# PEER gathers straight from the two expert tables, two slots behind one wait, in place of a joined copy of the tables

**Profiler page.** The page is one execution under the profiler, slowest core; times in us unless marked ns, Lnnn a source line. Parts: engine busy times, 40 slices in busy tenths (PEclk is TensorE's granted clock), DMA queues, the critical chain, the costliest instruction groups (busy, mean ns, idle before and its releaser), DMA issues. The chain is left out here.

```text
span 3419.1 us, 41254 instructions
## 1 busy us (share of the span) xinstructions
PE 2701.8 (79%) x15753; PEld 2241.9 (66%) x15753; DVE 2011.6 (59%) x3632; ACT 1185.8 (35%) x2151; POOL 840.8 (25%) x813
## 2 busy tenths in 40 slices
PE   6999768885555555555556679889999999899998
PEld 5887656674555545455545567667888777778886
DVE  3223574668766855784455545457875465678753
ACT  2111411345555555565556531242220102421201
POOL 0112442245444444444444412001000000110000
PEclk9999988997777787777777879989999999999999
DMA  8999979989999999999999952202333231023322
GB/s 284 300 297 281 289 245 280 292 318 419 421 421 421 420 421 421 416 416 421 421 420 418 421 210 92 68 1 92 96 94 93 80 117 56 7 87 98 97 88 80
DMA packets 158521, 848.26 MB, mean 248 GB/s; under 512 B 15824, under 2 KB 16080, under 8 KB 94736
## 3 DMA queue, kind: packets, MB, share of 16 engines
q0 software_dynamic: 113280, 680.83, 52.7%
q1 hardware_dynamic: 45072, 165.12, 14.5%
HBM read 841.70 MB, written 136.31 MB: 286 GB/s over the span
## 5 line engine op out<-in xcount | busy, mean ns | idle before, releaser
L195 PE MATMUL PS<-AR_r,RHI 128*128 128x512 f32 (+2 forms) x1912 | 753.9, 394 | 33.6 <-DVE RING_r L1638 7.1
L197 PE MATMUL PS<-AR_r,RING_r 128*128 128x512 f32 (+2 forms) x1912 | 748.5, 391 | 0.0
L944 PE MATMUL PS<-IDN,HL 128*128 128x128 f32 x2688 | 477.7, 347 | 340.2 <-ACT HL L1458 340.2
L1847 DVE SCALAR_TENSOR_TENSOR AR<-AR 128x1024 f32<-128x1024 f32 x410 | 501.5, 1224 | 398.7 <-DMA AR<-peer_uv,XC 358.3
L944 PEld LDWEIGHTS PS<-IDN,HL 128*128 128x128 f32 x2688 | 413.0, 181 | 404.9 <-ACT HL L1458 397.4
L196 PE MATMUL PS<-AR_r,RHI 128*128 128x512 f32 (+1 forms) x1688 | 659.2, 391 | 0.0
L573 POOL DMA_INDIRECT AR<-peer_uv,XC x398 | 455.9, 1145 | 540.0 <-ACT HL L1458 317.2
L1636 DVE CAST RHI<-RING 128x1024 fp32r<-128x1024 f32 x256 | 178.8, 698 | 450.0 <-DMA RING<-in_wstream 447.0
L195 PEld LDWEIGHTS PS<-AR_r,RHI 128*128 128x128 f32 x1912 | 366.2, 192 | 112.9 <-issue 20.8
L197 PEld LDWEIGHTS PS<-AR_r,RING_r 128*128 128x128 f32 x1912 | 365.4, 191 | 74.7
L944 PE MATMUL PS<-IDN,AR 128*128 128x128 f32 x1408 | 255.9, 353 | 198.0 <-ACT AR L1458 198.0
(11 more groups left out here) (374 smaller groups left out, 3563.8 us busy)
## 6 DMA issues: line engine op xcount, KB each, us to landing
RING<-in_wstream SPq DMA_DIRECT2D x304, 512.0 KB, 3.6
peer_uv<-in_peer_u POOLq DMA_DIRECT2D x64, 1024.0 KB, 11.1
peer_uv<-in_peer_v POOLq DMA_DIRECT2D x64, 1024.0 KB, 13.1
AR<-peer_uv,XC POOLq DMA_INDIRECT x398, 14.4
XL<-in_xl SPq DMA_DIRECT2D x1, 2048.0 KB, 7.7
AR<-in_strips POOLq DMA_DIRECT2D x1, 2048.0 KB, 7.8
out_x<-XL SPq DMA_DIRECT2D x4, 512.0 KB, 2.7
AR<-in_na_bias POOLq DMA_DIRECT2D x1, 1536.0 KB, 14.1
```

The lines of the kernel that those rows point to most:

```text
L195: pe.matmul(out, sh, mh, start=start, stop=False)
L197: return pe.matmul(out, sl, mh, start=False, stop=stop)
L944: mm = pe.matmul(sum_bank(tt, k), scaled_row(n)[:, P * k:P * k + P], IDN[:], start=(j == 0 and k % 4 == 0), stop=(j == SLOTS - 1), is_tran ...
L1847: dve.scalar_tensor_tensor(u, u, 1.0, HT[:, n // SLOTS, :], ALU.mult, ALU.mult, accum_out=RAW[:, n:n + 1]).then_inc(dotted, 1)
```

**Timings so far.**

| what | value |
|---|---|
| time, median of 3 | 3413.37 us (3404.31 to 3429.4) |
| profiled execution, its own time | 3420.92 us |
| its span | 3419.1 us |
| TensorE, VectorE, ScalarE, GpSimd busy | 79%, 59%, 35%, 25% |
| read from and written to HBM | 841.70 MB, 136.31 MB |
| first and last gather from `peer_uv` issued | 773.1 us, 1987.9 us |

**Task.**

```python
def peer_ffn(h, wq, sub_keys, u, v):
    ...
        q = (t @ wq).reshape(PEER_BLOCK, PEER_HEADS, 2, PEER_DQ // 2)
        s = jnp.einsum('tpcd,pckd->tpck', q, sub_keys).astype(jnp.float32)
        s1, i1 = lax.top_k(s[:, :, 0], PEER_TOPK)
        s2, i2 = lax.top_k(s[:, :, 1], PEER_TOPK)
        ...
        top, pos = lax.top_k(cand, PEER_TOPK)
        idx = jnp.take_along_axis(cidx, pos, axis=-1)
        g = jax.nn.softmax(top, axis=-1)
        a = jax.nn.gelu(jnp.einsum('tpkd,td->tpk', u[idx], t).astype(jnp.float32), approximate=False)
        return jnp.einsum('tpk,tpkd->td', (g * a).astype(t.dtype), v[idx])
```

**Change tried.** The table `peer_uv`, its copies and all waits for them are gone. The early slots are as they were. From slot 24 on, GpSimd acts at every second slot: one wait for the buffers of both slots, then the gather of the u rows of slot n, u of n + 1, v of n, v of n + 1, each of 128 rows of 4 KB. What VectorE waits for is both gathers of a slot.

```diff
@@ -57,8 +56,6 @@
 LAST = SLOTS * (TT - 1)
 NORM_COLS = (slice(0, LAST // SLOTS * P), slice(LAST // SLOTS * P, S))
 ADD_AT, SQUARE_AT, SUM_AT, ROOT_AT, SCALE_AT, LEAD_AT = (LAST + a for a in (24, 40, 56, 64, 72, 96))
-COPY_ROWS = 256
-COPIES, IN_FLIGHT = 2 * NKEYS * NKEYS // COPY_ROWS, 3
 
 
 SECTIONS = [("mod1", 16), ("q", 4), ("k", 4), ("v", 4), ("hq", 4), ("zf", 4), ("zb", 4), ("i", 4), ("g", 4),
@@ -135,8 +132,6 @@
         RLO, HL_R, HC_R, XC_R = (over(n, F32R) for n in ("RING", "HL", "HC", "XC"))
         RHI_F = over("RHI", F32)
         PS = ctx.enter_context(nc.psum_tensor("PS", [P, 8 * 512], F32))
-
-        PEER_UV = nc.dram_tensor("peer_uv", (NKEYS * NKEYS, 2 * D), F32, kind="Internal").ap()
 
         def bank(b, a=0, n=512):
             return PS[:, b * 512 + a:b * 512 + a + n]
@@ -381,7 +376,6 @@
         ho = {k: sem(f"ho_{k}") for k in ("o", "sq", "sum", "root")}
         wq_evac, ht_full, ht_evac = sem("wq_evacuated"), sem("ht_full"), sem("ht_evacuated")
         pk_s, pk_sc, pk_top, pk_exp, pk_idx = (sem(f"pk_{k}") for k in ("s", "sc", "top", "exp", "idx"))
-        uv_copied = [sem(f"peer_uv_copied{j}") for j in range(IN_FLIGHT)]
         row_landed = [sem(f"row_landed{j}") for j in range(NROW)]
         dotted = sem("rows_dotted")
         gelu, weight_ready, gate_ready = sem("gelu"), sem("weight_ready"), sem("gate_ready")
@@ -400,11 +394,6 @@
 
         SQUARES = ar(0, 4096).rearrange("p (k s) -> p k s", k=KT)
 
-        def copy_rows(pool, i):
-
-            rows, x = slice(COPY_ROWS * (i // 2), COPY_ROWS * (i // 2 + 1)), i % 2
-            pool.dma_start(PEER_UV[rows, D * x:D * x + D], t[("peer_u", "peer_v")[x]][rows]).then_inc(uv_copied[i % IN_FLIGHT], 16)
-
         def row(n):
 
             if n < EARLY:
@@ -413,7 +402,7 @@
 
         def row_signal(n):
 
-            return row_landed[n % NROW], 16 * (n // NROW + 1 + min(n // NROW + 1, EARLY // NROW))
+            return row_landed[n % NROW], 32 * (n // NROW + 1)
 
         def scaled_row(n):
 
@@ -457,22 +446,9 @@
         @nc_block.gpsimd
         def _(pool):
             steps = Steps(pool, pool_step)
-            to_copy = iter(range(COPIES))
-
-            def copies(n, in_flight=None, after_chunk=None):
-
-                for i in islice(to_copy, n):
-                    if in_flight is not None and i >= in_flight:
-                        a = i - in_flight
-                        pool.wait_ge(uv_copied[a % IN_FLIGHT], 16 * (a // IN_FLIGHT + 1))
-                    if after_chunk is not None:
-                        pool.wait_ge(chunk_used, next(after_chunk))
-                    copy_rows(pool, i)
-
-            def add_seven(s, ready, x, behind=0):
+            def add_seven(s, ready, x):
 
                 for k in range(KT - 1):
-                    copies(behind, in_flight=2)
                     after(pool, s, ready, k + 1, KT)
                     if k >= 2:
                         steps.wait()
@@ -483,13 +459,9 @@
                 ins.then_inc(seven_added, 1)
 
             passing(pool, 1)
-            pool.wait_ge(chunk_used, 1)
-            copies(8, in_flight=1)
-            copies(4, in_flight=2)
             pool.wait_ge(phase, 4 * 1)
             pool.dma_start(BT, t["na_bias"]).then_inc(s_bt, 16)
             passing(pool, 2)
-            copies(46, in_flight=3)
             pool.wait_ge(phase, 4 * 2)
             pool.dma_start(XCF, t["level_masks"]).then_inc(s_hm, 16)
 
@@ -500,8 +472,6 @@
                 off = QB * b - KC0[b]
                 if i >= 4:
                     pool.wait_ge(na["s"], i - 3)
-                if i % 16 not in (3, 6, 9, 12, 15):
-                    copies(1)
                 pool.tensor_tensor(NBM[i % 4].rearrange("p (k j) -> p k j", k=NA_KH), BT[:, h, :, QB - off:QB - off + KB],
                                    par("na_mask")[:, KB * b:KB * b + KB].unsqueeze(1).to_broadcast([P, NA_KH, KB]),
                                    ALU.add).then_inc(na["bias"], 1)
@@ -516,7 +486,6 @@
             pool.memset(MROWS[2], 0.0).then_inc(phase, 1)
             pool.wait_ge(phase, 4 * 3)
 
-            copies(2, in_flight=2)
             for d in range(2):
                 pool.memset(NEAR[d], 0.0).then_inc(hg["zero"], 1)
             for d in range(2):
@@ -534,17 +503,13 @@
                 ins.then_inc(hg["context"], 1)
             passing(pool, 4)
             passing(pool, 5)
-            copies(8, in_flight=2, after_chunk=iter(range(FIRST["mod2"] + 6, FIRST["mod3"] + 4, 3)))
-            copies(8, in_flight=2)
             pool.wait_ge(phase, 4 * 5)
             passing(pool, 6)
-            copies(6, in_flight=2)
             pool.wait_ge(phase, 4 * 6)
 
             pool.dma_start(KEYS, t["keys"]).then_inc(s_keys, 16)
-            add_seven(n2, "sq", SQUARES, behind=1)
+            add_seven(n2, "sq", SQUARES)
             passing(pool, 7)
-            copies(10, in_flight=2)
             for i, (tt, lo, hi) in enumerate(PARTS):
                 pool.wait_ge(pk_idx, i + 1)
                 for j in range(lo, hi):
@@ -554,23 +519,20 @@
                     if n == EARLY:
                         pool.wait_ge(chunk_used, FIRST["wq"] + 16)
                         pool.wait_ge(pk_s, 16)
-                        copies(COPIES)
-                        for x, s in enumerate(uv_copied):
-                            pool.wait_ge(s, 16 * len(range(x, COPIES, IN_FLIGHT)))
                     if NEARLY <= n < EARLY:
                         pool.wait_ge(scaled_used, n - NEARLY + 1)
+                    if n >= EARLY and n % 2 == 1:
+                        continue
+                    slots = (n, n + 1) if n >= EARLY else (n,)
                     if EARLY <= n < EARLY + NROW:
-                        pool.wait_ge(dotted, n - NROW + 1)
+                        pool.wait_ge(dotted, slots[-1] - NROW + 1)
                     if n >= EARLY + NROW:
-                        pool.wait_ge(row_scaled, n - NROW + 1)
-                    pick = bass.IndirectOffsetOnAxis(ap=IDX[:, n:n + 1], axis=0)
-                    if n < EARLY:
-                        for x, name in enumerate(("peer_u", "peer_v")):
-                            pool.indirect_dma_start(row(n)[:, D * x:D * x + D], None, t[name], pick
-                                                    ).then_inc(row_signal(n)[0], 16)
-                        copies(int(n % 3 == 2), in_flight=1)
-                    else:
-                        pool.indirect_dma_start(row(n), None, PEER_UV, pick).then_inc(row_signal(n)[0], 16)
+                        pool.wait_ge(row_scaled, slots[-1] - NROW + 1)
+                    for x, name in enumerate(("peer_u", "peer_v")):
+                        for a in slots:
+                            pick = bass.IndirectOffsetOnAxis(ap=IDX[:, a:a + 1], axis=0)
+                            pool.indirect_dma_start(row(a)[:, D * x:D * x + D], None, t[name], pick
+                                                    ).then_inc(row_signal(a)[0], 16)
             pool.wait_ge(scaled_used, SLOTS * TT)
             for dst, name in ((COS, "cos"), (SIN, "sin"), (HLF[:, 2048:4096], "decay"), (ar(19456, 512), "sb_masks")):
                 pool.dma_start(dst, t[name]).then_inc(s_even, 16)
```

More of the change, by code:

```diff
@@ L11 @@
 from contextlib import ExitStack
-from itertools import islice
 import concourse.bass as bass
```

**Outcome.** Change in run time: +2.9%.

The kernel takes 3516.23 us after the change (median of 4, 3513.79 to 3532.42), against 3421.39 us for the kernel before, run beside it. The ratio is 1.0294, with a 95% interval of 1.0239 to 1.0349: slower by about 95 us. The profiled execution has a span of 3514.9 us (before: 3419.1).

The account below looks back on a forecast made before the run. The prediction took GpSimd's issue of gathers, rather than DMA bandwidth, to bound the late gathers. From 3413 us it added 80 us there and took off 45 us ahead of them: 3448 us, range 3370 to 3560 us.

Parts of the forecast that it names:

- What would bound the gather phase: Late gathers: GpSimd's issue of four 4 KB-row gathers per pair of slots bounds them, rather than DMA bandwidth.
- The floor of a pair: Late gathers: four back-to-back issues of 0.95 us plus 0.30 us gap take at least 5.0 us, already the present period.
- The surcharge on it: Late gathers: 5.3 us per pair (5.0 to 5.7), 0.33 us more over 244 pairs, adding 80 us (0 to 180).
- the 1.24 us: Kernel before, late gathers: what GpSimd's issue of a gather after a wait took.
- DMA with 4 KB rows: Late gathers: DMA can press too; weight chunks in 4 KB rows suggested about 310 GB/s at full share, latency included.
- The turn of the four pairs: Late gathers' buffers: four pairs in flight give 21 us for issue (5), landing (7), dots and scaling (6): just enough.
- The front: Ahead of 773 us, without copies: gains of 20 us at start, 10 around second modulation, 15 in query projection; 45 us.
- The sum: Whole kernel: 3413 + 80 for the gathers - 45 ahead of them = 3448 us.
- The direction: Whole kernel: slower by over 1%, chance 0.50; within 1% had 0.28, faster by over 1% 0.22.
- The other side that was named: Issues at 1.25 us keep bandwidth's pace, gather phase stays 1215 us, 45 us or more ahead remain: 3365 us; no own chance.

**Why the prediction was right, and where its sizes were off.**

The main cause: without the joined table GpSimd has 976 late gathers (those from slot 24 on) to issue in place of 488. At 0.94 us and a gap of 0.30 us each they need 1210 us, which is already what the gather phase, from the first late gather to the last, took before (1214.8 us). On top of that, a gather that starts while VectorE runs the dot product of a slot (a dot), with both operands in SBUF, is held until the dot ends and takes 0.81 us more. What the late gathers take above 0.94 us each, the stretch, is 168.3 us in all. Before, GpSimd had 511 us of idle time in the phase, in which such delays were hidden; now it has none left, and the phase grows to 1383.1 us. Against that stand about 60 us won ahead of it and 13 us behind it. With the table given ready-made, so that only the copies were missing, the kernel took 3360.89 us; with the gathers changed as well it took 3516.23 us.

- **What would bound the gather phase.** The prediction named GpSimd's issue in place of DMA bandwidth. That holds. Between gathers of the kernel after GpSimd is idle for 5.8 us in all beyond the gaps of 0.30 us, and with half the bytes per gather (168 GB/s) the phase was not shorter but 1504.6 us. With the same gathers and bytes but dots of 64 columns it fell to 1255.4 us.
- **The floor of a pair.** The forecast for the four gathers of two slots (a pair) was 4 x 1.25 = 5.0 us at least, no better than the period of 4.97 us before. 976 x 1.24 us = 1210 us; with most of VectorE's dot work left out the phase was 1255.4 us, 5.15 us a pair. The floor was right: even undisturbed, the changed gathers only keep the old pace.
- **The surcharge on it.** This is the step that was mis-sized. The forecast took 5.3 us for a pair, 80 us in all; it measured 1383.1 / 244 = 5.67 us, 168 us in all, just inside its upper end of 5.7 us. The page before already showed a mean gather of 1145 ns, and 4 x (1.145 + 0.30) = 5.78 us was nearer. The prediction named this mean, and that VectorE is busy beside it, but it put the 1.24 us down to the wait in front of the gather and gave no working for 5.3 us. The wait is not the reason, and VectorE stays as busy after the change. In the kernel after, 444 gathers start under a running dot, and 439 of them end within 0.06 us of 0.81 us behind that dot's end; they make 141.7 of the 168.3 us of stretch. The 1.24 us of a gather behind a wait in the kernel before was the same thing, hidden in 2.5 us of idle time: 235 of its 488 late gathers started under a dot. In these two lines of its timeline the dot ends at 1986.81 and the gather 0.81 us later. When the dots of the kernel after read their second operand from PSUM, as long and as many, the stretch fell to 51.4 us and the kernel to 3402.6 us.

```profile
1985.58 1.23 DVE L1847 SCALAR_TENSOR_TENSOR AR<-AR 128x1024 f32<-128x1024 f32 x1 [1.24 <-DMA AR<-peer_uv,XC]
...
1986.40 1.22 POOL L573 DMA_INDIRECT AR<-peer_uv,XC  x1 [2.48 <-ACT HL L1458]
```

- **DMA with 4 KB rows.** The prediction held it possible that 4 KB rows would press towards 310 GB/s. They did not: the kernel after moved 346 to 396 GB/s, and with dots of 64 columns in place of 1024, the same gathers moved 403 to 409 GB/s. A DMA share of 0.95 to 1.01 in the kernel after looked like full engines and was not the limit.
- **The turn of the four pairs.** The prediction held four pairs of buffers for just enough, at 18 us of use in a turn of 21 us. They were enough, with more to spare: no gather waited for a buffer for long (5.8 us in all), and a pair first gathered at 1304.88 us was scaled by 1320.31 us and gathered into again at 1326.21 us, so 15.4 us of 21.3 us were used.
- **The front.** Ahead of the gather phase the forecast was a gain of 45 us, and 60 us were measured at the first late gather, in part from other places: 12 us by the start of the attention (forecast 20), 16 us more in the recurrence (forecast none), 18 us in modulation and output projection (forecast 10), 14 us in the early slots (forecast 15). The missed piece is a wait in GpSimd's queue: behind the attention it stood 31.2 us at a copy before it came to the memsets that VectorE needed; they started at 417.0 us, and at 382.6 us after the change. The first line is from GpSimd's timeline of the kernel before, the second from that kernel's waits from 395 to 520 us.

```profile
413.31 0.58 POOL L406 DMA_DIRECT2D peer_uv<-in_peer_u  x1 [31.16 <-DMA peer_uv<-in_peer_u]
...
DVE AR L1777 <- POOL AR L521: 17.4, 1, 17.4
```

- **The sum.** +80 - 45 = +35 us was forecast, and +168 - 60 - 13 = +96 us came (the 13 us behind the gather phase were not forecast; 8 of them are the last rows, which land sooner). The direction, to which the prediction gave 0.50, and the range (3370 to 3560 us) held. The surcharge was 88 us too small and the gains in front and behind 28 us too small; that they offset each other in part was luck. The other side that was named, the phase keeping its 1215 us, failed by the stretch; with the second operand of the dots in PSUM the phase came near it, to 1271.9 us.
- **Part of the loss is the order alone.** The prediction did not weigh it. With u, v, u, v behind the same common wait the kernel took 3473.47 us, 43 us less; with a wait for each slot, and so also u, v, u, v, 3466.47 us. In the order u, u, v, v the rows of both slots land one gather apart, two dots run back to back, and a gather that meets the start of the second waits all of it out (one took 1.97 us). As many gathers start under a dot in either order (444 and 436); they wait 142 us there in the one and 82 us in the other.

The Trainium skill, "SBUF — State Buffer", section "🔬 SBUF: two separate sides", says that VectorE and GpSimd share one pair of SBUF ports under an exclusive lock, which a VectorE operation with two SBUF inputs takes part in only against a GpSimd operation that reads SBUF (the gathers read their indices there), and that the one that starts first keeps it for its whole length. The traces agree for a gather that starts under a dot: with both inputs in SBUF it ends about 0.81 us behind the dot, with one in PSUM most take 0.94 us. They do not show the other half: a dot that starts 0.21 us into a gather (1304.22 us, in the kernel with a wait for each slot) still takes 1.22 us. Which access of the gather is held was not separated.

**What to carry to other kernels.**

Before fewer bytes or fewer copies are traded for more gathers, multiply the number of gathers by what GpSimd takes for one, gap included, and compare with the period of the stage; an undisturbed gather cost 1.24 us here whether its rows had 2, 4 or 8 KB. Take the mean of the page for the duration, not the shortest ones, and give it a range: it was 1.14 us before the change and 1.11 us after it, but 1.06 to 1.24 us in kernels that had the gathers in another order or half as large, and so VectorE's dots at another place among them. Once the issuing engine has no idle time left, the order of the gathers decides when the work they feed runs, and that alone moved this kernel by 43 us.

**What the runs showed of the hardware that was not expected.**

- A gather issued by GpSimd is not slowed in proportion by a VectorE operation with two SBUF operands: if it starts under it, it waits for its end and then needs 0.81 us more. In the kernel after, a gather that started 0.02 us ahead of a dot (1310.00 and 1310.02 us) took its 0.94 us.
- Halving the bytes of each late gather made the kernel 123 us slower (3639.73 us in one run, against 3516.23 us). The rows landed sooner, and the dots stood where more of each held a gather up: the stretch was 290 us in all, against 168 us.
- The DMA share stood at 0.95 with 346 GB/s in the kernel after and at 1.01 to 1.03 with 401 to 409 GB/s in the kernels with undisturbed gathers: a share near 1 did not mean that the engines were at their rate. In the kernel before they moved 421 GB/s with 8 KB rows. Whether 4 KB rows could reach that was not tried.
- It is not the dot alone. About 27 us of the stretch in the kernel after fell on gathers that were not under a dot, and 25 us of it on 25 gathers that started under a `TENSOR_TENSOR` of VectorE with two inputs in SBUF (0.56 to 2.29 us long). All 25 end 0.81 to 0.83 us behind it, as with the dots:

```profile
928.62 2.29 DVE L1890 TENSOR_TENSOR AR<-AR,PAR 128x2048 f32<-128x2048 f32 x1
928.78 2.95 POOL L534 DMA_INDIRECT AR<-in_peer_v,XC  x1 [0.30 <-issue]
...
934.99 2.29 DVE L1890 TENSOR_TENSOR AR<-AR,PAR 128x2048 f32<-128x2048 f32 x1
936.19 1.91 POOL L534 DMA_INDIRECT RHI_f<-in_peer_v,XC  x1 [0.30 <-issue]
```
